# Few-row products of four stages run over all 128 rows, with zeros in the rows that were left out

## The diff under test

All of L1089, L1173, L1216 and L1218 are now products over 128 rows. The rows that were not part of the product before hold zeros in at least one operand:

- `one_hot` is a full column of the identity, so all of its rows but one are zero; `rows`, `b_s` and `crow` are zeroed by a memset in the rows that have no data.
- `fq` becomes `fqz`, a tile of 512 columns for each of the 8 heads, with the head's 64 rows in their place and zeros in the other 64; it lies in the whole fourth buffer. The product takes all 128 rows of `fk`, those of two heads, and the zeros leave one of them. A new kind of phase, `halves`, writes it: a memset of all 4096 columns ahead of the first unit's stores, then four stores of 64 rows for what were two of 128.
- ScalarE's load of `b_s` waits for its memset (`bs_zeroed`).

The number and the order of TensorE's instructions stay as they are.

```diff
@@ -199,8 +199,9 @@
         w_st = place("w_st", 4 * CH, at_b[4])
         HALF = KT // 2 * S
         half_buf = lambda name, i, h: place(name, HALF, at_b[i] + h * HALF * 4)
-        fq, fk, sq_t, sk = half_buf("fq", 0, 0), half_buf("fk", 0, 1), half_buf("sq_t", 1, 0), half_buf("sk", 1, 1)
+        fk, sq_t, sk = half_buf("fk", 0, 1), half_buf("sq_t", 1, 0), half_buf("sk", 1, 1)
         fv, sv = half_buf("fv", 2, 0), half_buf("sv", 2, 1)
+        fqz = place("fqz", HA * S, at_b[3])
         fox_o, sb_o = half_buf("fox_o", 4, 0), half_buf("sb_o", 4, 1)
         SB_COLS = S * (S // CH + 1) // 2
         sp_a = [place(f"sp_a{i}", SB_COLS, at_b[3] + i * SB_COLS * 4) for i in range(3)]
@@ -278,6 +279,7 @@
         scaled, xh_ready, xn_ready = sem("scaled"), sem("xh_ready"), sem("xn_ready")
         out_stored = sem("out_stored")
         gate_in, bs_in, ws_in = sem("gate_in"), sem("bs_in"), sem("ws_in")
+        bs_zeroed = sem("bs_zeroed")
         gw_h, gw_l = sem("gw_h"), sem("gw_l")
         pre_mm, pre_taken, f_ready = sem("pre_mm"), sem("pre_taken"), sem("f_ready")
         gates_mm, abs_ready, ln_ready, lf_ready = sem("gates_mm"), sem("abs_ready"), sem("ln_ready"), sem("lf_ready")
@@ -357,12 +359,12 @@
 
         stages.append(Norm("attn", src_x, "x", lambda k: vcol("attn_norm_g_2", k)))
         W2 = HA * DHA
-        for i, (name, to) in enumerate((("fq", fq), ("fk", fk), ("fv", fv), ("sq", sq_t), ("sk", sk), ("sv", sv))):
+        for i, (name, to) in enumerate((("fq", fqz), ("fk", fk), ("fv", fv), ("sq", sq_t), ("sk", sk), ("sv", sv))):
             if name[1] == "v":
                 stages.append(Phase(name, "natstore", "w_in_2", i * W2, 2, "xn", natural=True, dst={"x": nat(to, W2)}))
             else:
-                stages.append(Phase(name, "store", "w_in_2", i * W2, 2, "xn", scale=DHA ** -0.5 if name[1] == "q" else 1.0,
-                                    dst=lambda k, to=to: tile(to, k)))
+                stages.append(Phase(name, "halves" if name == "fq" else "store", "w_in_2", i * W2, 2, "xn",
+                                    scale=DHA ** -0.5 if name[1] == "q" else 1.0, dst=lambda k, to=to: tile(to, k)))
             if name in ("fq", "fk"):
                 stages.append(dict(stage="f_pre" if name == "fq" else "fgates"))
         stages.append(dict(stage="fox"))
@@ -733,6 +735,7 @@
             act.dma_start(gate_b[:, :], d["gate_b"]).then_inc(gate_in, 16)
             act.wait_ge(gate_in, 32)
             nc.scalar.activation(gate_wh[:, :], gate_w[:, :], ACT.Copy).then_inc(gw_h, 1)
+            act.wait_ge(bs_zeroed, 1)
             act.dma_start(b_s[0:4, :], d["b_s"]).then_inc(bs_in, 16)
 
             def gate_pre_acts(st):
@@ -1021,9 +1024,9 @@
             def ada_rest(st):
                 ada_columns(ada_steps(ada_stages[-1], ada_stages[-1].n), False)
 
-            def one_hot(n, r):
-
-                return const("ident")[0:n, r:r + 1].to_broadcast([n, P])
+            def one_hot(r):
+
+                return const("ident")[:, r:r + 1].to_broadcast([P, P])
 
             def gate_pre_acts(st):
 
@@ -1086,7 +1089,7 @@
                     g = chunk_of[di][pos]
                     if j >= 2:
                         pe.wait_ge(ml_p, j - 1)
-                    pe.matmul(bank[j % 2][:, 0:2 * CH], one_hot(64, gcol(di, g, e)), rows[0:64, :], start=True, stop=True)
+                    pe.matmul(bank[j % 2][:, 0:2 * CH], one_hot(gcol(di, g, e)), rows[:, :], start=True, stop=True)
                     for kk in range(2):
                         ct = e * 2 + kk
                         ins = pe.matmul(bank[j % 2][:, 2 * CH:3 * CH], key(g, ct),
@@ -1170,7 +1173,7 @@
                     for ct in range(KT):
                         to, g = bank[4 + n % 2 * 2 + ct // 4][:, ct % 4 * CH:(ct % 4 + 1) * CH], ct // 2
                         pe.matmul(to, v_nat[n % 2][:, ct * CH:(ct + 1) * CH], w_st[:, g * CH:(g + 1) * CH], start=True, stop=False)
-                        ins = pe.matmul(to, one_hot(4, g), b_s[0:4, :], start=False, stop=True)
+                        ins = pe.matmul(to, one_hot(g), b_s[:, :], start=False, stop=True)
                     ins.then_inc(sg_m, 1)
 
                 pe.wait_ge(xn_ready, st["ntiles"])
@@ -1212,10 +1215,10 @@
                     if n >= 3:
                         pe.wait_ge(at_exp, n - 2)
                     if h < HA:
-                        pair, half = h // 2, slice(h % 2 * DHA, (h % 2 + 1) * DHA)
-                        pe.matmul(to, fq[half, pair * S + i * CH:pair * S + (i + 1) * CH], fk[half, pair * S:pair * S + T],
+                        pair = h // 2
+                        pe.matmul(to, fqz[:, h * S + i * CH:h * S + (i + 1) * CH], fk[:, pair * S:pair * S + T],
                                   start=True, stop=False)
-                        pe.matmul(to, one_hot(HA, h), crow[0:HA, 0:T], start=False, stop=False)
+                        pe.matmul(to, one_hot(h), crow[:, 0:T], start=False, stop=False)
                         ins = pe.matmul(bank[n % 3][:, T - CH:T], const("ident"), const("npen_ge"), start=False, stop=True)
                     else:
                         for kk in range(DHX // P):
@@ -1444,6 +1447,16 @@
                             ins = nc.vector.tensor_scalar(ph.more["dst"](k * 2 + n), banks(slot, ph.segs[0])[n],
                                                           ph.more["scale"], None, ALU.mult)
                         ins.then_inc(bank_free, 1)
+                    elif ph.kind == "halves":
+                        if k == 0:
+                            then(nc.vector.memset(fqz[:, :], 0.0))
+                        for n in range(2):
+                            for i in range(2):
+                                rows_of = slice(i * DHA, (i + 1) * DHA)
+                                ins = nc.vector.tensor_scalar(ph.more["dst"](4 * k + 2 * n + i)[rows_of, :],
+                                                              banks(slot, "x")[n][rows_of, :], ph.more["scale"], None,
+                                                              ALU.mult)
+                        ins.then_inc(bank_free, 1)
                     elif ph.kind == "natstore":
                         for seg in ph.segs:
                             for n in range(TOKENS[seg] // 256):
@@ -1527,6 +1540,7 @@
 
             nc.vector.memset(eps[:, :], EPS).then_inc(eps_ready, 1)
             nc.vector.memset(silu_c[:, :], 0.0).then_inc(c_zeroed, 1)
+            nc.vector.memset(b_s[:, :], 0.0).then_inc(bs_zeroed, 1)
             dve.wait_ge(x_in, 32)
             nc.vector.tensor_tensor(resid[:, :], resid[:, :], pos[:, :], ALU.add).then_inc(pos_added, 1)
             for n in first_norms:
@@ -1603,6 +1617,7 @@
 
             def gate_rows(st):
 
+                then(nc.vector.memset(rows[64:128, :], 0.0))
                 dve.wait_ge(rows_mm, 1)
                 then(nc.vector.tensor_copy(rows_in[0:64, :], bank[6][0:64, 0:2 * CH]))
                 then(nc.vector.tensor_copy(rows[0:64, CH:2 * CH], rows_in[0:64, CH:2 * CH]))
@@ -1779,6 +1794,7 @@
 
                 if n0 == 0:
                     dve.wait_ge(fg_rows, 1)
+                    then(nc.vector.memset(crow[:, :], 0.0))
                     nc.vector.tensor_copy(crow[0:HA, :], bank[7][0:HA, :]).then_inc(fg_crow, 1)
                 for n in range(n0, n1 + 4):
                     if n < n1:
```

## The computation

```python
# block 1: mLSTM, chunks of 128, 4 heads of 256, two directions (one chunk of one head)
#   row vectors over the chunk's positions (a running maximum, cumulative forget sums) enter every score matrix
# block 1: spatial gating, 4 groups, chunks of 128
mixed = jnp.einsum('gts,bnsgc->bntgc', w_s, vn) + jnp.swapaxes(b_s, 0, 1)[:, :, None]
# block 2: forgetting attention, 8 heads of 64
logits = jnp.einsum('bhqd,bhkd->bhqk', qi, k) * scale
logits = logits + ci[..., None] - c[:, :, None, :]      # c = cumsum(log f)
logits = jnp.where(kpos[None, :] <= qpos[:, None], logits, -jnp.inf)
p = jax.nn.softmax(logits, axis=-1)
out = jnp.einsum('bhqk,bhkd->bhqd', p, v)
```

## Baseline

| | us |
|---|---|
| median of 3 runs | 3003.03 |
| lowest, highest | 3002.55, 3004.39 |
| span of the profiled execution | 2997.2 |
| mLSTM, 32 steps | 918 to 1053 |
| spatial gating | 1354 to 1407 |
| forgetting attention | 2068 to 2207 |

### Profiler output for the unedited kernel

One profiled execution on the slowest core, in us unless ns is written; L12 is line 12 of the kernel. 1 busy time (PEld: TensorE's weight loads), 2 busy tenths in 40 slices (PEclk: granted clock), 3 DMA queues, 4 the chain that ended last, 5 costly groups with the idle time before them and its releaser, 6 DMA issues.

```text
span 2997.2 us, 33955 instructions
## 1 busy us (share of the span) xinstructions
PE 2822.1 (94%) x13328; PEld 2205.9 (74%) x13328; DVE 1130.6 (38%) x1845; ACT 788.3 (26%) x1093; POOL 865.4 (29%) x246
## 2 busy tenths in 40 slices
PE   7799999997999999999989999799988898899997
PEld 1688888885898867786768887587546685677775
DVE  1776566335237954102431111411223333342323
ACT  1211111123314332331222212321246322332322
POOL 0232222232221224340434344232000251334433
PEclk9899999998999999996999999898679899999999
DMA  8234433133240034450223332231000231233331
GB/s 291 85 112 125 128 112 120 56 64 54 45 70 2 1 55 96 81 96 28 86 76 91 98 96 84 60 98 57 1 0 1 71 113 56 57 98 94 97 86 60
DMA packets 291849, 232.37 MB, mean 78 GB/s; under 512 B 8724, under 2 KB 282264, under 8 KB 291736
## 3 DMA queue, kind: packets, MB, share of 16 engines
q1 hardware_dynamic: 263216, 204.19, 26.1%
q10 hardware_dynamic: 28520, 26.59, 2.8%
HBM read 228.66 MB, written 2.10 MB: 77 GB/s over the span
## 4 chain that ended last, share of the span: by engine, by line
issue 77%; POOL 14%; PE 8%; DVE 1%; POOLq 0%; ACT 0%; DVEq 0%; ACTq 0%
POOL w_l L565 14%; PE bank L947 1%; PE bank L1122 1%; PE bank L1108 1%; PE bank L932 1%; PE bank L934 1%; PE bank L933 1%; PE bank L1092 1%; PE bank L1089 1%; PE bank L1106 0%; PE bank L1112 0%; PE bank L1080 0%; POOLq L572 0%; PE bank L1110 0%; PE bank L975 0%
## 5 line engine op out<-in xcount | busy, mean ns | idle before, releaser
L565 POOL TENSOR_TENSOR w_l<-raw,w_h 128x2048 fp32r<-128x2048 f32 x178 | 831.1, 4669 | 1972.9 <-ACT w_h L612 1972.9
L947 PE MATMUL bank<-xn_h,w_h 128*128 128x512 f32 x1824 | 735.5, 403 | 83.0 <-DVE xn_l L1522 33.9
L947 PE MATMUL bank<-xn_l,w_h 128*128 128x512 f32 x1824 | 727.9, 399 | 0.0
L947 PE MATMUL bank<-xn_h,w_l 128*128 128x512 f32 x1824 | 727.2, 399 | 0.0
L612 ACT ACTIVATE w_h<-raw 128x2048 fp32r<-128x2048 f32 x178 | 340.5, 1913 | 697.7 <-PE bank L947 610.6
L947 PEld LDWEIGHTS bank<-xn_h,w_h 128*128 128x128 f32 x1824 | 347.2, 190 | 177.7 <-issue 76.4
L947 PEld LDWEIGHTS bank<-xn_l,w_h 128*128 128x128 f32 x1824 | 347.1, 190 | 84.7 <-issue 1.2
L947 PEld LDWEIGHTS bank<-xn_h,w_l 128*128 128x128 f32 x1824 | 346.6, 190 | 85.3
L947 PE MATMUL bank<-hid_h,w_h 128*128 128x512 f32 x720 | 290.4, 403 | 6.6 <-DVE hid_l L1776 2.8
L947 PE MATMUL bank<-hid_l,w_h 128*128 128x512 f32 x720 | 285.5, 396 | 0.0
L947 PE MATMUL bank<-hid_h,w_l 128*128 128x512 f32 x720 | 285.3, 396 | 0.0
(11 more groups left out here) (301 smaller groups left out, 3618.5 us busy)
## 6 DMA issues: line engine op xcount, KB each, us to landing
raw<-in_w_ffn_in SPq DMA_DIRECT2D x88, 512.0 KB, 5.0
raw<-in_w_in SPq DMA_DIRECT2D x88, 512.0 KB, 6.3
ada_w<-in_w_ada ACTq DMA_DIRECT2D x24, 1024.0 KB, 5.1
raw<-in_w_up SPq DMA_DIRECT2D x44, 512.0 KB, 4.9
raw<-in_w_ffn_out SPq DMA_DIRECT2D x32, 512.0 KB, 4.3
buf<-in_w_ada SPq DMA_DIRECT2D x6, 2048.0 KB, 19.6
raw<-in_w_out SPq DMA_DIRECT2D x16, 512.0 KB, 4.4
raw<-in_w_mkv SPq DMA_DIRECT2D x16, 512.0 KB, 4.4
```

What stands on the lines that cost most here:

```text
L565: nc.gpsimd.tensor_tensor(w_l[slot][:, :], raw[slot][:, :], w_h[slot][:, :].bitcast(F32), ALU.subtract).then_inc(lo_ready, 1)
L947: ins = pe.matmul(banks(slot, seg)[n], w[slot][:, ws], x[part][:, xs], start=opens, stop=(kt == ph.kts - 1 and w is w_l), skip_group_check ...
```

## Expected

TensorE bounds the kernel, by a low clock and exposed weight loads tied to row counts; 31.1 + 57.3 + 6 - 0.5 = 93.9 us gained, forecast 2909 us, own range 2894 to 2932, 8-in-10 range 2890 to 2950.

## Measured

The edit saved 3.1% of the run time.

| | before | after |
|---|---|---|
| median, us | 3003.7 (3002.55 to 3004.39, 4 runs) | 2909.41 (2907.55 to 2911.65, 4 runs) |
| ratio | | 0.9688, interval 0.9674 to 0.9702 |
| span of the profiled execution, us | 2997.2 | 2905.8 |
| gating stage, first mix to the next weight product | 51.2 | 23.7 |
| forgetting attention | 138.1 | 79.7 |

The forecast was 2909 us. The page of the changed kernel first: the sixes and the seven of the earlier trace rows are gone.

What follows compares the result with a forecast made beforehand.

Steps and rivals of the forecast that it cites:

- What bounds the kernel: Gating stage and forgetting attention: TensorE bounds, at mean clocks 0.54 and 0.64, with weight loads exposed where row counts change.
- the change removes both: Gating stage, forgetting attention, mLSTM: row count 128 everywhere removes both the low clock and the exposed weight loads.
- Gating stage: Gating stage: from 51.2 us to 20.1 us, including a 4.0 us wait for VectorE; gain 31.1 us.
- VectorE's 10.60 us of work in four parts stays beside it: Gating stage: VectorE's parts, on average 2.7 us, fit beside 4.5 us of a mix plus its transposes.
- Forgetting attention: Forgetting attention: from 138.1 us to 80.8 us, 72.0 of work plus 8.8 of waits; gain 57.3 us.
- mLSTM: mLSTM: TensorE saves 12.8 us, VectorE's waits limit the gain to between 0 and 11.6 us; 6 taken.
- What is added: Added memsets and stores: cost on the path 0.5 us, the `crow` memset; `fqz` memset and extra stores hidden.
- a stop of GpSimd would be hidden: Around `fq`: even if GpSimd's `w_l` split stopped for the whole `fqz` memset, the delay stays hidden before the `fk` phase.
- Sum: Whole kernel: 93.9 us gained, span 2997.2 to 2903.3 us, plus 5.8 us around it, 2909 us.
- A: Gating and attention: zero rows leave the clock as it is, only exposed loads go; 2956 us, chance 0.14.
- B: Clock comes back but loads stay exposed, 2946 us, or it comes back in part, 2945 us; chance 0.12.
- C: Slower: no gains, `fqz` memset takes 26 us and TensorE waits 12; 3016 us, chance 0.04 with no gain.

Runs made afterwards that it cites:

- gating_64: Kernel before with the gating stage's bias product over 64 rows instead of 4, 60 of them zeros, the other product kept at 128; 2982.91 us.

## Afterwards

### Why the prediction was right, step by step

**What bounds the kernel.** Right: TensorE, through its clock and its exposed loads, both tied to the row count. Both conditions went with the rows, and the gating runs separate them as 18.8 and 11.9 us. The step that they belong together, "the change removes both", held; what the prediction could not know is that zeros count, and the run over 128 rows of zeros but one shows it.

**Gating stage.** 20.1 us was forecast, 23.7 measured. The mixes were right: 14.3 + 1.8 = 16.1 us, and the products fill 16.3. The step that failed is "VectorE's 10.60 us of work in four parts stays beside it", at the price of before. In before GpSimd's split ran from 1383.58 to 1388.08 us, in a wait of VectorE for TensorE; now it meets a cast. The term was 3.2 us too good, and the runs without the meeting give 20.5 us.

**Forgetting attention.** 80.8 us forecast, 79.7 measured. The waits were forecast with 8.8 us and are 9.0 in eight. The work, 72.0 us by the sum, is 79.7 - 9.0 = 70.7 us. The 2.32 us of the earlier trace rows was a time to the last instruction's end; from start to start the same eight take 2.16 us (2046.23 to 2048.39). With that the sum would have been 72.0 - 24 x 0.16 = 68.2 us, and the measured work lies between. At this size it changed nothing; but a time to the end is the wrong one to multiply.

**mLSTM.** 6 was taken, 7.9 measured, inside 0 to 11.6. The mechanism held: VectorE's waits for these products went, except the one at the start, and the 12.8 us that TensorE saves did not come through. The term was mis-sized by caution; the 8.3 us of waits behind the start, to which the prediction said it was near, were the answer.

**What is added.** The `crow` memset took 0.48 us for 0.5. The `fqz` memset took 3.47 us for 4.3, the four stores 2.79 for 2.6, and both are hidden. The step that a stop of GpSimd would be hidden was not needed: the split took 4.62 us as before.

**Sum.** The span was forecast at 2903.3 and is 2905.8 us, 2.5 too low: the forecast gained 3.6 too much in gating and 1.4 ahead of attention, 1.1 too little in attention and 1.9 in mLSTM, and 0.5 is scatter. The step "the median lies 5.8 us above that span, which is the time around it" was wrong: in every later run the time is 1.8 us above its own span. The other 4.0 us are then a quick execution in the profile: with 1.8 us around it its span of 2997.2 us makes 2999.0 us, less than any of the timed runs. The changed kernel's profiled execution was a quick one too (2907.62 us, median 2909.41), so median and span lie 3.6 us apart there. That is 2.2 us less than forecast and hides the 2.5. The sum was thus right to 2.5 us, and the 0.4 us between forecast and median are luck.

**The rivals.** A (2956 us) falls with the clock at 1.00, and its ground, the zeros, with the run over 128 rows of zeros but one. The rule of the Trainium skill named with it (TensorE: Matmul & The Clock Gate, Part 1) gave no reason for a busy TensorE to be slow; the run with 4 rows is busy for 27.87 of 28.00 us at 0.58. B (2945 us) would have needed exposed loads or half a clock, and neither is there. Its price for the gating stage, 12 us, is what the run over 64 rows shows. Its rule (the Trainium skill, the same page, Part 3) is not borne out as the prediction took it. The section also names the background weight buffer as a way for a load to run ahead, which the prediction left out; no run here shows such a buffer. What they show is that 128-row products one behind another are 0.11 us apart, with weight loads busy for 16.11 of 17.00 us beside them. C would have needed a memset of 26 us; it took 3.47.

### What to carry to other kernels

Where a product over few rows stands in turns with full ones, read two things: the granted clock of the stretch, and whether pairs are further apart than their columns ask. Filling up with zeros cured both here, 94 us of 3003, and where the order is free, grouping products of equal row count does nearly the same without a memset. What such a gain is worth is set by the engine beside it: its waits if it is the bound (mLSTM), and once TensorE is quick, its collisions with a third engine (the cast in the gating stage).

### What the runs showed of the hardware

**The clock follows the rows in use.** A TensorE that is busy without a gap falls to 1.2 GHz with 4-row products (0.58 over the stretch), stays at 2.4 GHz in the gating stage with 64 and 128 in turns, and with 128 rows of which one is not zero. In attention the mean clock went 0.64, 0.79, 0.96, 1.00 as products were widened, the last 0.98 in one of seven traces. What exactly is counted stays open. So does why the grouped 4-row products held the clock where those in turns did not, though the instructions are the same; the exposed loads are the difference between the two.

**A change of rows costs about 0.2 us**, at full clock, for every pair of instructions (0.42 beside 0.22), and nothing inside a group (16 instructions over 4 rows in 1.97 us).

**A cast waits for GpSimd.** 128x512 from SBUF to SBUF took 0.43 us alone and 3.60, 3.61 and 3.41 us where it began inside GpSimd's 4.5 us split, ending 0.3 us behind it. In `gating_64` one began 0.4 us before the split's end (1379.43 us) and took 0.70 us, to 1379.72. VectorE's product of a bank and a buffer, begun inside the same split, took its usual 0.69 us. The Trainium skill (SBUF — State Buffer, SBUF: two separate sides) calls the port pair that VectorE and GpSimd share "an **exclusive lock**, not a bandwidth split"; the trace agrees, to 0.3 us.

**A wide memset is cheaper by the column:** 3.47 us for 4096 columns, 0.48 for 512, 0.27 for 256.
